# State-space chunk stage: skip term by scaled x and an identity matmul, norm weights moved into the output weights

### Which function is being tuned?

```python
def ssd_branch(z, xbc, dtf, dtb, ..., d_skip, norm_g):
    ...
    y = ssd_chunked(xs, dt_f, A_f, Bm, Cm) + fl(ssd_chunked(fl(xs), fl(dt_b), A_b, fl(Bm), fl(Cm)))
    y = y + d_skip.astype(jnp.float32).reshape(N_SSD_GROUPS, HPG)[:, :, None] * xs.astype(jnp.float32)
    gsz = D_INNER // N_SSD_GROUPS
    y = y.reshape(b, l, N_SSD_GROUPS, gsz) * jax.nn.silu(z.astype(jnp.float32)).reshape(b, l, N_SSD_GROUPS, gsz)
    y = y * lax.rsqrt(jnp.mean(y * y, axis=-1, keepdims=True) + EPS)
    y = y * norm_g.astype(jnp.float32).reshape(N_SSD_GROUPS, gsz)
    return y.reshape(b, l, D_INNER).astype(z.dtype)
...
        ys = ssd_branch(z, xbc, dtf, dtb, ...) @ P['w_ssd_out'][i]
        mixed = jax.nn.sigmoid(ga) * ya + jax.nn.sigmoid(gs) * ys
```

### Which lines change?

Three things are changed. GpSimd no longer builds diagonal matrices: ScalarE scales the 64 columns of x of each head by that head's weights (`xw`), and TensorE turns `xw` by a matmul with the identity. This product now stands behind that of the carried states and not ahead of it. The norm's weights leave VectorE, whose four scalings of a unit become one product; ScalarE multiplies the output weights of blocks 2 to 7 by them, eight pieces a block, and GpSimd those of blocks 0 and 1. GpSimd splits these two blocks as soon as they have come, and not between later units. `gain` lies at an address that stays free into the output stage and is handed to it.

```diff
--- before.py
+++ after.py
@@ -1662,7 +1662,11 @@
                 if c + 2 < KT:
                     u = c + 2
                     act.wait_ge(w_in[u % 2], 16 * (u // 2))
+                    for kk in range(KT):
+                        part = raw[:, u % 2, kk * P:(kk + 1) * P]
+                        act.activation(part, part, ACT.Copy, scale=gain[:, kk:kk + 1]).then_inc(w_scaled, 1)
                     act.wait_ge(mm_done, u - 1)
+                    act.wait_ge(w_scaled, KT * (u - 1))
                     act.activation(whi[:, u % 2, :], raw[:, u % 2, :], ACT.Copy).then_inc(w_hi, 1)
                 if c in (3, 4):
                     out_w.split_hi(act, c - 3)
@@ -1778,16 +1782,16 @@
         o_far[0] = O_ST + 2 * 5120
 
         br = [tile(f"b{s}", [P, KT, P]) for s in range(2)]
-        di = [tile(f"di{s}", [P, HPG, P]) for s in range(2)]
+        xw = [tile(f"xw{s}", [P, HPG, SSD_HEAD]) for s in range(2)]
         cb_s = [tile(f"cb{s}", [P, P]) for s in range(2)]
...
@@ -1905,17 +1909,12 @@
                                    ).then_inc(same_step, 1)
                 pool.wait_ge(same_step, 9)
 
-            def diagonal(w):
-                t, g = w // 2, w % 2
-                if w >= 2:
-
-                    pool.wait_ge(m_used, 4 * w - 7)
-                pool.tensor_tensor(di[g][:, :, :], ident.unsqueeze(1).to_broadcast([P, HPG, P]),
-                                   per_head(same[:, t, g * HPG:(g + 1) * HPG], P), ALU.mult).then_inc(di_ready, 1)
-
             def split_next(n, low):
                 if not low:
-                    pool.wait_ge(next_in, 32)
+                    pool.tensor_tensor(next_raw[:, n, :].rearrange("p (k c) -> p k c", k=KT),
+                                       next_raw[:, n, :].rearrange("p (k c) -> p k c", k=KT), per_head(gain[:, :], P), ALU.mult
+                                       ).then_inc(next_scaled, 1)
+                    pool.wait_ge(next_scaled, n + 1)
                     pool.tensor_copy(next_hi[:, n, :], next_raw[:, n, :]).then_inc(next_split, 1)
                 else:
                     pool.wait_ge(next_split, 2 * n + 1)
@@ -1923,10 +1922,10 @@
                                        ).then_inc(next_split, 1)
 
             same_token()
-            for w in range(UNITS):
-                diagonal(w)
-                if w in (9, 11, 13, 15):
-                    split_next((w - 9) // 4, w % 4 == 3)
+            pool.wait_ge(next_in, 32)
+            for n in range(2):
+                split_next(n, False)
+                split_next(n, True)
 
         @block.tensor
         def _(pe):
@@ -1955,7 +1954,6 @@
 
             def apply(w):
                 t, g, s = w // 2, w % 2, w // 2 % 2
-                pe.wait_ge(di_ready, w + 1)
                 if g == 0:
                     pe.wait_ge(x_in[s], 32 * (t // 2 + 1))
                 if w >= 2:
@@ -1966,16 +1964,16 @@
                 def x_of(h):
                     return xs[s][:, h * SSD_HEAD:(h + 1) * SSD_HEAD]
 
-                for c in range(4):
-                    for par in range(2):
-                        h = 2 * (4 * g + c) + par
-                        pe.matmul(out[par][:, c, :], x_of(h), di[g][:, h % HPG, :], start=(c == 0), stop=False)
                 pe.wait_ge(c_ready, w + 1)
                 for c in range(4):
                     for par in range(2):
                         h = 2 * (4 * g + c) + par
                         pe.matmul(out[par][:, c, :], hs[s][part(t), h * SSD_HEAD:(h + 1) * SSD_HEAD],
-                                  cs[g][part(t), h % HPG, :], start=False, stop=False)
+                                  cs[g][part(t), h % HPG, :], start=(c == 0), stop=False)
+                pe.wait_ge(xw_ready, w + 1)
+                for c in range(4):
+                    for par in range(2):
+                        pe.matmul(out[par][:, c, :], xw[g][:, 2 * c + par, :], ident, start=False, stop=False)
                 for c in range(4):
                     if c == 0:
                         pe.wait_ge(m_ready, 2 * w + 2)
@@ -2012,15 +2010,27 @@
 
             def exp(w, p):
                 act.wait_ge(merged, 2 * w + p + 1)
-                if w == 1:
-
-                    act.wait_ge(same_step, 9)
                 if w >= 2:
 
                     act.wait_ge(m_used, 4 * (w - 2) + 4)
                 act.activation(mx[(2 * w + p) % 4][:, :, :], seg_of(0, p), ACT.Exp
                                ).then_inc(exped, 1)
 
+            def weighted_x(w):
+                t, g, s = w // 2, w % 2, w // 2 % 2
+                if w == 0:
+                    act.wait_ge(same_step, 9)
+                if g == 0:
+                    act.wait_ge(x_in[s], 32 * (t // 2 + 1))
+                if w >= 2:
+
+                    act.wait_ge(m_used, 4 * w - 7)
+                for j in range(HPG):
+                    h = g * HPG + j
+                    ins = act.activation(xw[g][:, j, :], xs[s][:, h * SSD_HEAD:(h + 1) * SSD_HEAD], ACT.Copy,
+                                         scale=same[:, t, h:h + 1])
+                ins.then_inc(xw_ready, 1)
+
             def square(w):
                 act.wait_ge(gated, w + 1)
                 if w:
@@ -2054,6 +2065,7 @@
             cb_copy(0)
             exp(0, 0)
             exp(0, 1)
+            weighted_x(0)
             for w in range(UNITS + 2):
                 if 1 <= w <= UNITS:
                     square(w - 1)
@@ -2063,6 +2075,8 @@
                     exp(w + 1, 1)
                 if 1 <= w <= UNITS:
                     root(w - 1)
+                if w + 1 < UNITS:
+                    weighted_x(w + 1)
                 if w >= 2:
                     split(w - 2)
 
@@ -2103,16 +2117,12 @@
                 dve.tensor_tensor(u[w % 2][:, :, :], yt[w % 2][:, :, :], zs[s][:, 4 * g:4 * g + 4, :], ALU.mult).then_inc(gated, 1)
 
             def norm(w):
-                g = w % 2
                 dve.wait_ge(rstd, w + 1)
                 if w:
 
                     dve.wait_ge(lo_done, w)
-                for c in range(4):
-                    ins = dve.scalar_tensor_tensor(out=v[:, c, :], in0=u[w % 2][:, c, :],
-                                                   scalar=gain[:, 4 * g + c:4 * g + c + 1], in1=rs[w % 2][:, :],
-                                                   op0=ALU.mult, op1=ALU.mult)
-                ins.then_inc(normed, 1)
+                dve.tensor_tensor(v[:, :, :], u[w % 2][:, :, :], rs[w % 2][:, :].unsqueeze(1).to_broadcast([P, 4, P]), ALU.mult
+                                  ).then_inc(normed, 1)
 
             def rest(w):
                 t, g = w // 2, w % 2
```

More of the change, by code:

```diff
@@ L1607, in stage_out_att, with stage_out_ssd @@
     return mm_done, used, stored
-def stage_out_ssd(k, ctx, block, hi, lo, mixed, ring, y_lo_done, next_split, out_w):
+def stage_out_ssd(k, ctx, block, hi, lo, mixed, ring, y_lo_done, next_split, gain, out_w):
     nc, d = k.nc, k.d
@@ L1622, in stage_out_ssd @@
         g_in = k.sems(ctx, f"so_g_in0", f"so_g_in1")
-        w_hi, w_lo, mm_done, sig, used, prod_done, range_done, mixed_last = k.sems(
-            ctx, *(f"so_{n}" for n in ("w_hi", "w_lo", "mm", "sig", "used", "prod", "range", "mixed_last")))
+        w_scaled, w_hi, w_lo, mm_done, sig, used, prod_done, range_done, mixed_last = k.sems(
+            ctx, *(f"so_{n}" for n in ("w_scaled", "w_hi", "w_lo", "mm", "sig", "used", "prod", "range", "mixed_last")))
         @block.sync
@@ L1780, in stage_ssd_scan @@
         br = [tile(f"b{s}", [P, KT, P]) for s in range(2)]
-        di = [tile(f"di{s}", [P, HPG, P]) for s in range(2)]
+        xw = [tile(f"xw{s}", [P, HPG, SSD_HEAD]) for s in range(2)]
         cb_s = [tile(f"cb{s}", [P, P]) for s in range(2)]
         eps = tile("eps", [P, 1])
-        gain = tile("gain", [P, KT])
+        gain = k.at("scan_gain", [P, KT], F32, O_KEEP + 256)
         dsk = tile("dsk", [P, N_SSD])
@@ L1787, in stage_ssd_scan @@
             "row_in", "bc_in", "e_in", "x_in", "z_in"))
-        names = ("par_in", "bct_in", "ones_set", "same_step", "di_ready", "eps_set", "seg_done", "merged", "exped", "cb_done", "cb_ready", "m_ready",
+        names = ("par_in", "bct_in", "ones_set", "same_step", "xw_ready", "eps_set", "seg_done", "merged", "exped", "cb_done", "cb_ready", "m_ready",
                  "c_ready", "m_used", "y_done", "gated", "squared", "ms_done", "logged", "rstd", "normed", "hi_done", "lo_done")
-        (par_in, bct_in, ones_set, same_step, di_ready, eps_set, seg_done, merged, exped, cb_done, cb_ready, m_ready, c_ready, m_used, y_done, gated,
+        (par_in, bct_in, ones_set, same_step, xw_ready, eps_set, seg_done, merged, exped, cb_done, cb_ready, m_ready, c_ready, m_used, y_done, gated,
          squared, ms_done, logged, rstd, normed, hi_done, lo_done) = k.sems(ctx, *(f"scan_{n}" for n in names))
@@ L1807, in stage_ssd_scan @@
         next_raw, next_hi, next_lo = ring
-        next_in, next_split = k.sems(ctx, "scan_next_in", "scan_next_split")
```

(4 more changed lines are left out.)

### What did one profiled run look like?

One profiled execution on the slowest core, in us unless ns is written; L12 is line 12 of the kernel. 1 busy time (PEld: TensorE's weight loads), 2 busy tenths in 40 slices (PEclk: granted clock), 3 DMA queues, 4 the chain that ended last, 5 costly groups with the idle time before them and its releaser, 6 DMA issues. The chain is left out here.

```text
span 1819.1 us, 26279 instructions
## 1 busy us (share of the span) xinstructions
PE 1703.8 (94%) x10038; PEld 1401.2 (77%) x10039; DVE 919.0 (51%) x1031; ACT 578.2 (32%) x969; POOL 443.7 (24%) x303
## 2 busy tenths in 40 slices
PE   7999999999999989998889999997999998997997
PEld 6878888877877867787777888786777876785786
DVE  4202777202133147733898324313767889941674
ACT  5211222231111146642333213212534442443232
POOL 1011111111111101004242022000255664652330
PEclk9999999999999999998885999999999999998999
DMA  6211222333455321037764344224866777743452
GB/s 213 79 58 59 78 78 82 121 86 92 143 179 182 120 73 32 26 116 232 210 187 126 122 133 164 67 85 129 293 212 246 278 285 285 276 171 130 137 196 93
DMA packets 117131, 267.18 MB, mean 147 GB/s; under 512 B 13027, under 2 KB 60851, under 8 KB 117036
## 3 DMA queue, kind: packets, MB, share of 16 engines
q1 hardware_dynamic: 101068, 211.08, 35.6%
q0 software_dynamic: 8320, 30.43, 5.0%
q10 hardware_dynamic: 7648, 24.35, 3.8%
HBM read 194.27 MB, written 71.55 MB: 146 GB/s over the span
## 5 line engine op out<-in xcount | busy, mean ns | idle before, releaser
L2231 DVE TENSOR_TENSOR ex_wlo<-ex_raw,ex_whi 128x1024 fp32r<-128x1024 f32 x102 | 156.7, 1538 | 9.7 <-ACT ex_whi L2225 6.5
L2227 DVE CAST ex_whi<-ex_raw 128x1024 fp32r<-128x1024 f32 x96 | 108.5, 1131 | 45.3 <-DMA ex_raw<-experts 40.7
L2809 PE MATMUL rt_p<-ex_whi,ex_xh 128*128 x280 | 113.9, 407 | 18.1 <-DVE ex_wlo L2231 9.3
L286 PE MATMUL rest_p<-hi_h,whi_in 128*128 128x512 f32 (+1 forms) x480 | 121.7, 362 | 0.0
L286 PE MATMUL rest_p<-lo_h,whi_in 128*128 128x512 f32 (+1 forms) x480 | 120.3, 359 | 0.0
L286 PE MATMUL rest_p<-hi_h,wlo_in 128*128 128x512 f32 (+1 forms) x480 | 120.1, 359 | 0.0
L2811 PE MATMUL rt_p<-ex_whi,ex_xl 128*128 x280 | 110.2, 394 | 0.0
L2810 PE MATMUL rt_p<-ex_wlo,ex_xh 128*128 x280 | 110.1, 393 | 0.0
L960 POOL TENSOR_TENSOR wlo_in<-wraw_in,whi_in 128x1024 fp32r<-128x1024 f32 x18 | 43.9, 2438 | 228.7 <-ACT whi_in L923 228.7
L286 PEld LDWEIGHTS rest_p<-hi_h,whi_in 128*128 128x128 f32 x480 | 80.0, 188 | 21.7 <-issue 7.6
L2765 POOL TENSOR_TENSOR ex_xl<-ex_xs,ex_xh 128x1024 fp32r<-128x1024 f32 x35 | 88.3, 2524 | 14.7 <-ACT ex_xs L2210 14.3
(11 more groups left out here) (413 smaller groups left out, 4059.2 us busy)
## 6 DMA issues: line engine op xcount, KB each, us to landing
ex_raw<-experts SPq DMA_DIRECT2D x96, 512.0 KB, 6.4
wraw_in<-units SPq DMA_DIRECT2D x36, 512.0 KB, 4.2
y_slots<-ex_y ACTq DMA_DIRECT2D x35, 512.0 KB, 4.3
rest<-rest_out SPq DMA_DIRECT2D x20, 640.0 KB, 5.6
scan_e<-erow SPq DMA_DIRECT2D x32, 256.0 KB, 4.4
xtok<-conv_tok SPq DMA_DIRECT2D x10, 640.0 KB, 3.3
z_x<-x SPq DMA_DIRECT2D x10, 512.0 KB, 4.1
ao_gate<-rest SPq DMA_DIRECT2D x8, 640.0 KB, 6.0
```

The costliest lines, as they stand in the source:

```text
L286: mm = pe.matmul(out[:, n, 0:size], w[:, kk, :], h[:, kk, c:c + size], start=(kk == 0 and w is whi and h is hi), stop=(kk == ktiles - 1 an ...
L2227: eng.tensor_copy(self.hi[:, e % 2, n, :], self.raw[e % 2][:, n, :]).then_inc(self.w_hi[n], 1)
L2231: eng.tensor_tensor(self.lo[:, e % 2, n, :], self.raw[e % 2][:, n, :], self.hi[:, e % 2, n, :].bitcast(F32), ALU.subtract).then_inc(self.w ...
L2809: pe.matmul(gu[s][:, :], xh[s][:, kk, :], hi, start=(kk == 0), stop=False)
```

### How long did it take before?

| what | us |
|---|---|
| median of three runs | 1822.79 (1821.04 to 1828.41) |
| the profiled execution | 1820.88 |
| its span in the trace | 1819.1 |
| TensorE matmul busy | 1703.8 (94%) |
| VectorE busy | 919.0 (51%) |
| ScalarE busy | 578.2 (32%) |
| GpSimd busy | 443.7 (24%) |

### Did it help?

Change in run time: -1.2%.

The changed kernel takes 1802.0 us (median of four executions, 1797.5 to 1807.3) where the kernel before took 1822.3; the ratio is 0.988, with a 95% interval of 0.985 to 0.992. The profiled execution took 1803.1 us.

What follows compares the result with a forecast made beforehand. VectorE, held up by GpSimd, and TensorE at half clock took turns as the chunk stage's limit; TensorE would become it. Taking 17 us from twelve units and nothing elsewhere, 1822.8 - 17 = 1806 us, range 1786 to 1820.

Steps and rivals of the forecast that it cites:

- GpSimd's product holds VectorE up for about 1.5 us a unit: Chunk stage: VectorE's subtraction takes 2.19 us beside GpSimd's product, against 0.68 for gating without it; cost 1.5 us a unit.
- the twelve middle units: Chunk-stage units from 871.28 to 967.25 us: 96 us before, 74 to 82 after, a gain of 14 to 22, 17 taken.
- 7.29 to 5.3: VectorE's time for a chunk-stage unit: 7.29 us less 1.5 for GpSimd's product and 0.45 for the norm's scaling, leaving 5.3.
- nothing from the other eight units: Eight of the chunk stage's twenty units, outside the twelve middle ones, were given no gain; at half clock TensorE sets 10 us.
- the 6.2 that was assumed: TensorE's time for the 90 matmul records of a chunk-stage unit, 6.2 us, making TensorE the limit after the change.
- ScalarE's eight copies: Chunk stage: eight added 64-column copies on ScalarE, about 1.5 us a unit by estimate, for which it has room.
- the eight new copies for each later block of output weights: Output stage: 5.5 us of slack before TensorE reaches the third weight block at 1045 us hold ScalarE's eight new copies.
- The 0.45 us of the norm: Chunk stage: VectorE's scaling by the gain, 1.13 us in four pieces, becomes one product of 0.68, 0.45 less a unit.
- The forecast of the other side: Clock stays at half through the twelve middle units, 120 instead of 96 us, kernel 1847 us; slower was given 0.10.

### Why was the prediction right in its total and wrong in where the time lay?

**What was right.** The forecast was 1806 us with a range of 1786 to 1820; the kernel took 1802.0, a ratio of 0.988 (0.985 to 0.992). The reason given first was that GpSimd's product holds VectorE up for about 1.5 us a unit. The main cause of the measured gain is indeed that this product left GpSimd, where it held up VectorE, made TensorE pause behind it, and so came with the lower clock. Put back into the changed kernel, with nobody reading it, it took 17.3 of the 20.3 us away (1819.3 us), and VectorE was busy 1.3 us a unit longer. At half its width it took clearly less, 1807.3 us, which is not clear of the changed kernel. Left out of the kernel before, with no engine taking over its work (TensorE used the first chunk's diagonal matrices again), it brought 1796.8 us. In the changed kernel VectorE was busy 70.4 us in the twelve middle units, 94.0 before: 2.0 us a unit less, as forecast (7.29 to 5.3).

**The step that failed: "nothing from the other eight units".** The prediction took the last six units, at half clock with TensorE busy all the time, as a stretch where VectorE's relief is worth nothing. They went from 46.6 to 37.0 us, about half of the gain. The lower clock does not belong to the stretch. In the kernel before a GpSimd instruction of 2.80 us held a VectorE product for 2.84 us, TensorE stood still for 3.85 us, and went on at 0.50 of full speed (1.2 of 2.4 GHz). With GpSimd's products left out, the same six units ran at clock 1.00 and took 32.0 us. With the products kept and only TensorE's order changed, they ran at 0.87 and took 40.4 us, although VectorE was busy longer in them than before (38.4 us, not 33.8); so part of what the changed kernel gained there can be its new order.

**The term that was mis-sized: the twelve middle units.** A gain of 14 to 22 us was forecast for them, 17 taken; 9.1 came (96.0 to 86.9 us). The sum let TensorE be busy without a wait. It was busy 78.0 us, about as long as before (78.5), at a clock of 0.88 (0.87 before), so the clock gave nothing back here; and it still waited 8.9 us: 3.9 for VectorE's carried product, 3.8 for loads of decay rows (one wait of 3.4), 1.2 for ScalarE's scaled x. The unit before the weight splits took 8.5 us, 2.7 us of that wait in it, and the next, in which the splits hold VectorE up, 12.4; the other ten took 6.6 on average, some of them 5.8 to 5.9, against the 6.2 that was assumed. The two errors, of about -8 and +10 us, cancelled in the total, and that is luck. The two first gatings also moved closer (8.5 to 4.9 us), but the first came 4.5 us later, within the scatter of its time over all the traces (861.9 to 868.1).

**ScalarE and the output stage.** ScalarE's eight copies take 2.0 us a unit and not 1.5, and had room but for the 1.2 us above. From the last gating to the end the kernel took 805 us before and after: the eight new copies for each later block of output weights cost nothing that can be seen, as forecast.

**The 0.45 us of the norm.** The prediction took it off VectorE's time of a unit but let TensorE set the pace, so that it should count for little. With the norm's weights back on VectorE the changed kernel took 1802.3 us: as a whole, with GpSimd's two scalings of the output weights gone as well, it counts for nothing that could be measured. Nor does the new form of the skip product: with the diagonal matrices back, but built by ScalarE, it took 1805.5 us.

**What the prediction did not see: the order.** The change also puts TensorE's carried product ahead of the skip product. The kernel before with this order alone took 1805.7 us (ratio 0.989), as good as the whole change. It is not a second gain: without GpSimd's products the kernel took 1796.8 us in the old order and 1799.1 in the new. In the middle units the order moves the moment at which the GpSimd product starts: its mean duration was 2.78 us and not 2.13, so that GpSimd did more of the waiting, and VectorE's instructions with both inputs in SBUF were busy 65.0 us in twelve units and not 76.7. In the six last units it relieved VectorE of nothing, and what gained there was the clock (0.87, not 0.59). So the same gain could be had in the kernel before with GpSimd's products in place. How much of the changed kernel's gain its new order brings is not shown: the old order in the changed kernel was not tried.

**The forecast of the other side** was the lower clock through all the middle units, 1847 us. It did not come; the clock there was 0.88 after and 0.87 before.

**What stays open.** Why the clock stayed at 0.50 for about 40 us in the last units of the kernel before, also with the weight splits moved away from them (46.6 us at 0.60), and came back within about 7 us of each fall in the changed kernel with late splits, is not settled. The record shows only a pattern: stretches of 30 to 41 us at 0.50 stand in all three traces with the skip product first and in none of the eight with the carried product first. Why the product costs more in the changed kernel (1819.3 us) than in the kernel before with the carried product first (1805.7 us), though both have it in every unit and the same order, is known only in part. Over the undisturbed time of its instructions with both inputs in SBUF (an estimate from their medians), VectorE was held 21 us in the twelve middle units of the first and 12 in those of the second, against 25 in the kernel before. Why the two meet less often in the second is open; the kernels also differ in ScalarE's work and in where the weight splits stand, and splits moved late in the changed kernel cost 9.7 us by themselves.

### What carries over to other kernels?

Before GpSimd is given elementwise work beside a busy VectorE, look at the maxima of VectorE's instructions with both inputs in SBUF: a median of 0.68 us with a maximum of 2.8 is this collision, and it counts as VectorE's time. A stretch at the lower clock is not a fixed part of the sum: look at what stood still before the clock fell, and whether the change takes that away; but one fall in the changed kernel had no wait of TensorE over 0.33 us in the 11 us before it, so this is a question to test and not a rule. Where two engines collide in every round, the order of work on a third one can decide which of them waits; try it first, as it is the cheapest change, and test each part of a change by itself.

### What did the runs show of the hardware that was not expected?

- The collision has a direction. A GpSimd product that takes 1.90 us alone took 3.67 us while VectorE's product ran at its full 1.21 us, and elsewhere the GpSimd product ran in 1.90 us while VectorE's took 2.19, not 0.68.
- TensorE's clock can stay at half while it is busy all the time: in the kernel before it was 0.50 from 965 to about 1005 us, and from 985 to 995 TensorE was busy 10 of 10 us. Of the Trainium skill, TensorE: Matmul & The Clock Gate, section What's actually happening, says that the gate follows how busy TensorE has been and that activity releases the throttle. By that the busy stretch should have brought the full clock back; the trace shows it for the fall after TensorE's pause of 3.85 us, but not for the return, and the measurement decides.
- The clock fell to 0.50 behind pauses of TensorE of 3.85 and 2.21 us, and at about 973 us of the changed kernel also where no wait from 962 us on had been longer than 0.33 us. It came back there by 977 us.
